# One inference step of a hybrid retention and attention trunk on eight cores: common loads ahead of the role branches, and a shared, quarter-wise start of the first products

### Which function is being tuned?

```python
def _layer(x, c, pos, ret_state, k_buf, v_buf, norm_g, w_ada, b_ada, w_in, sink, w_out):
    mod = jax.nn.silu(c) @ w_ada + b_ada
    shift, scale, gate = jnp.split(mod[:, None, :], 3, axis=-1)
    h = _rmsnorm(x, norm_g) * (1.0 + scale) + shift
    rq, rk, rv, rg, aq, ak, av, ag = _in_proj(h, w_in)
    rq = _rope(rq.astype(jnp.float32), pos)
    rk = _rope(rk.astype(jnp.float32), pos) * (RET_DK ** -0.5)
    ...
        r_out, r_state = _retention_prompt(rq, rk, rv)
    ...
    r_out = _head_norm(r_out).reshape(B, L, RET_WIDTH).astype(x.dtype) * jax.nn.silu(rg)
    ...
        a_out = _swa_prompt(aq, ak, av, sink)
    ...
    a_out = a_out * jax.nn.silu(ag)
    y = jnp.concatenate([r_out, a_out], axis=-1) @ w_out
    x = x + gate * y
    return x, r_state, new_k, new_v
```

### What was edited?

SyncE issues the loads that are the same on all cores (columns, identity, rows and columns of tiles one and two, all modulation pieces, four weight halves, the decay table) before it reads the core's number and branches; ScalarE's tanh, VectorE's silu and GpSimd's constants go ahead of the branches too. The second tile's rows get a buffer of their own. Tile two's S and V steps move behind the modulation: on cores with a prefix they lie, with the second weight's quarters, between and behind the halves of the first product. ScalarE and VectorE each modulate half of the first two tiles. Low parts of the weights become steps of their own (Wl), and the first product of a weight so split waits by quarter.

```diff
@@ Plan.dense
             self.weight_of[block, key] = weight
+            first = "D" not in self.count
+            self.first_dense_of_weight.setdefault(weight, (block, key))
             put("D", (block, key))
+            for step in between_first if first else ():
+                put(*step)
             short_steps()
             put("E", (block, key))
+            for step in behind_first if first else ():
+                put(*step)
@@ Plan._deal
-        for kind, i in (("A", 0), ("A", 1), ("A", 2), ("A", 3), ("S", 0), ("A", 4), ("V", 0), ("A", 5), ("A", 6), ("A", 7), ("S", 1), ("V", 1),
-                        ("M", 0), ("W", 0), ("W", 1), ("P", 0), ("L", 0), ("W", 2), ("W", 3)):
+        for kind, i in (("A", 0), ("A", 1), ("A", 2), ("A", 3), ("S", 0), ("A", 4), ("V", 0), ("A", 5), ("A", 6), ("A", 7), ("M", 0),
+                        ("W", 0), ("W", 1), ("P", 0), ("Wl", 0), ("Wl", 1), ("W", 2), ("W", 3), ("L", 0), ("Wl", 2), ("Wl", 3)):
             put(kind, i)
-        for q in range(4, 8):
-            if self.prefix:
-                put("W", q)
-            else:
+        if self.prefix:
+            between_first = (("S", 1), ("V", 1), ("W", 4), ("W", 5), ("P", 1), ("Wl", 4), ("Wl", 5), ("W", 6), ("W", 7), ("L", 1))
+            behind_first = (("Wl", 6), ("Wl", 7))
+        else:
+            between_first = (("S", 1), ("V", 1), ("P", 1), ("L", 1))
+            behind_first = ()
+            for q in range(4, 8):
                 after(2, "W", q)
-        for kind, i in (("S", 2), ("P", 1), ("L", 1), ("S", 3)):
-            put(kind, i)
-        prepare = [x for x in prepare if x not in self.nth]
+        prepare = [x for x in prepare if x not in self.nth and x not in between_first]
@@ SyncE, ahead of its branches (and taken out of them)
+            any_plan = plans[0]
+            sp.dma_start(cols, mod_cols).then_inc(cols_loaded, 16)
+            sp.dma_start(ident[:, :], ident_tab).then_inc(ident_loaded, 16)
+            sp.dma_start(x_row[:, :], x_rows[0]).then_inc(row_loaded, 16)
+            load_x_cols(any_plan, 0)
+            for r in range(ADA_PIECES):
+                load_ada_piece(r)
+            for q in range(2):
+                load_half(any_plan, q)
+            sp.dma_start(second_row, x_rows[1]).then_inc(second_row_loaded, 16)
+            load_x_cols(any_plan, 1)
+            for q in range(2, 4):
+                load_half(any_plan, q)
+            sp.dma_start(vdec[:, :, :], vdec_tab).then_inc(vdec_loaded, 16)
             on_each_core(sp, program)
@@ SyncE, step S
                         m = key
-                        if m + 1 < M:
+                        nxt = 2 if m == 0 else m + 1
+                        if m != 1 and nxt < M:
                             sp.wait_ge(ssq_done, m + 1)
-                            sp.dma_start(x_row[:, :], x_rows[plan.tile_of_h(m + 1)]).then_inc(row_loaded, 16)
+                            sp.dma_start(x_row[:, :], x_rows[plan.tile_of_h(nxt)]).then_inc(row_loaded, 16)
@@ ScalarE, step P
-                        for k in range(KC):
+                        n_k = 4 if m < SHARED_H else KC
+                        for k in range(n_k):
...
-                        A(hh[:, m % H_RING], x_t[:, m % 2], ACT.Copy).then_inc(h_hi, 1)
+                        A(hh[:, m % H_RING, 0:n_k], x_t[:, m % 2, 0:n_k], ACT.Copy).then_inc(h_hi, 1)
@@ VectorE
+                    elif kind == "P" and key < SHARED_H:
+                        m = key
+                        c = 1 if plan.tile_of_h(m) == SAMPLE else 0
+                        if m == 0:
+                            dve.wait_ge(mod_set, ADA_GROUPS + 1)
+                        dve.wait_ge(*tr_used(plan, "V", m))
+                        for k in range(4, KC):
+                            last = V.tensor_scalar(x_t[:, m % 2, k], x_t[:, m % 2, k], h_scale[:, k, c:c + 1], h_shift[:, k, c:c + 1],
+                                                   ALU.mult, ALU.add)
+                        last.then_inc(late_half_done, 1)
+                        dve.wait_ge(late_half_done, m + 1)
+                        V.tensor_copy(hh[:, m % H_RING, 4:KC], x_t[:, m % 2, 4:KC]).then_inc(late_half_hi, 1)
...
-                    elif kind == "W":
+                    elif kind == "Wl" or kind == "W" and not plan.low_apart(key):
@@ TensorE, steps D and E
+                        by_quarters = plan.low_apart(4 * w) and plan.first_dense_of_weight[w] == key
...
+                        elif kind == "D" and by_quarters:
+                            pe.wait_ge(h_hi, m + 1)
+                            if m < SHARED_H:
+                                pe.wait_ge(late_half_hi, m + 1)
                         elif kind == "D":
                             pe.wait_ge(h_lo, m + 1)
                         if kind == "D":
-                            pe.wait_ge(w_lo, 4 * (w + 1))
+                            if not by_quarters:
+                                pe.wait_ge(w_lo, 4 * (w + 1))
                             z_bank_free(d)
...
                             for i, (a, b) in enumerate(products[:half]):
+                                if by_quarters and i % 2 == 0:
+                                    pe.wait_ge(w_hi if i < KC else w_lo, 4 * w + i % KC // 2 + 1)
                                 mm(z_bank[d % 2][:, 0:n], a, b, start=i == 0, stop=False)
                         else:
                             for i, (a, b) in enumerate(products[half:]):
+                                if by_quarters and i in (0, 2):
+                                    pe.wait_ge(w_lo, 4 * w + 2 + i // 2 + 1)
+                                elif by_quarters and i == 4:
+                                    pe.wait_ge(h_lo, m + 1)
```

More of the change, by code:

```diff
@@ L61 @@
 LATE = 7
+SHARED_H = 2
 LATE_LOADS = 1 + 3 + 1
@@ L89, in __init__ @@
         self.steps, self.nth, self.count = [], {}, Counter()
-        self.weight_of, self.last_dense_of_weight, self.last_dense_of_h = {}, {}, {}
+        self.weight_of, self.last_dense_of_weight, self.last_dense_of_h, self.first_dense_of_weight = {}, {}, {}, {}
         self._deal()
@@ L107, in kv_of, with low_apart @@
         return 0 if key[0] == "halo" else key[1] + self.halo
+    def low_apart(self, q):
+        return ("Wl", q) in self.nth
     def through(self, kind, key):
@@ L343, in build_program @@
         fin_g = sb("fin_g", [P, D])
+        second_row = out_gate[:, :]
         decay = sb("decay", [P, COLS])
@@ L406, in build_program @@
         w_hi, w_lo = sem("w_hi"), sem("w_lo")
-        row_loaded, ssq_done, mean_done, rstd_done, rstd_spread = (sem(n) for n in (
-            "row_loaded", "ssq_done", "mean_done", "rstd_done", "rstd_spread"))
+        second_row_loaded, row_loaded, ssq_done, mean_done, rstd_done, rstd_spread = (sem(n) for n in (
+            "second_row_loaded", "row_loaded", "ssq_done", "mean_done", "rstd_done", "rstd_spread"))
         xt_loaded = [sem(f"xt{i}_loaded") for i in range(2)]
         rope_loaded = [sem(f"rope{i}_loaded") for i in range(H_RING)]
-        h_done, h_hi, h_lo = (sem(n) for n in ("h_done", "h_hi", "h_lo"))
+        h_done, h_hi, h_lo, late_half_done, late_half_hi = (sem(n) for n in ("h_done", "h_hi", "h_lo", "late_half_done", "late_half_hi"))
         dense_done = sem("dense_done")
@@ L583, in program @@
                 M = plan.h_count
-                sp.dma_start(cols, mod_cols).then_inc(cols_loaded, 16)
-                sp.dma_start(ident[:, :], ident_tab).then_inc(ident_loaded, 16)
-                sp.dma_start(x_row[:, :], x_rows[plan.tile_of_h(0)]).then_inc(row_loaded, 16)
                 for kind, key in plan.steps:
[L588 to L596, removed]
+                    if kind == "S":
                         m = key
-                        if m + 1 < M:
+                        nxt = 2 if m == 0 else m + 1
+                        if m != 1 and nxt < M:
                             sp.wait_ge(ssq_done, m + 1)
-                            sp.dma_start(x_row[:, :], x_rows[plan.tile_of_h(m + 1)]).then_inc(row_loaded, 16)
+                            sp.dma_start(x_row[:, :], x_rows[plan.tile_of_h(nxt)]).then_inc(row_loaded, 16)
                         if 2 <= m:
@@ L691, in program @@
                 M = plan.h_count
[L692 to L695, removed]
                 if not plan.halo:
@@ L726, in program @@
                         g.tensor_tensor(f_rstd, f_mean, neg_half[:, 0:1], ALU.pow).then_inc(f_rstd_done, 1)
+            g.memset(c_wide, 0.0).then_inc(wide_set, 1)
+            g.memset(neg_half, -0.5)
+            g.memset(norm_eps, NORM_EPS)
+            g.memset(gn_eps, GN_EPS)
             on_each_core(pool, program)
@@ L735, in program @@
                 M = plan.h_count
-                act.wait_ge(cols_loaded, 16)
-                A(c_th, c_in, ACT.Tanh, scale=0.5).then_inc(c_tanh, 1)
                 seen = Counter()
@@ L741, in program @@
                         m = key
-                        act.wait_ge(row_loaded, 16 * (m + 1))
```

(18 more changed lines are left out.)

### Where does the old version spend its time?

How to read it: one execution, slowest core, us unless ns; L and a number is a source line. 1 busy time by engine, 2 the same in 40 slices (tenths; PEclk the granted TensorE clock), 3 DMA queues, 4 the chain that set the end, 5 groups by cost and what they waited for, 6 DMA issues and landing times.

```text
span 586.4 us, 6705 instructions; the slowest of 8 cores (536.7 to 586.4 us)
## 1 busy us (share of the span) xinstructions
PE 515.1 (88%) x2567; PEld 419.4 (72%) x2567; DVE 243.5 (42%) x331; ACT 228.3 (39%) x462; POOL 30.8 (5%) x83
## 2 busy tenths in 40 slices
PE   0054299999999999999999999999999999799794
PEld 0000188878888888888888888888888887688673
DVE  0000654334344343434334343444444444876813
ACT  0100775543334543345433553345321354452401
POOL 0000011000100000000100001000000000000101
PEclk9999999999999999999999999999999999899978
DMA  1499759843433323233332323333100462426001
GB/s 16 117 322 336 286 173 310 288 157 94 119 96 93 108 79 115 79 113 87 84 110 86 115 78 106 89 95 105 50 1 1 146 235 77 151 91 224 23 15 72
DMA packets 22620, 72.46 MB, mean 124 GB/s; under 512 B 2584, under 2 KB 9248, under 8 KB 19488
## 3 DMA queue, kind: packets, MB, share of 16 engines
q1 hardware_dynamic: 22560, 71.74, 38.1%
HBM read 70.29 MB, written 1.45 MB: 122 GB/s over the span
## 4 chain that ended last, share of the span: by engine, by line
PE 83%; DMA 5%; issue 4%; DVE 3%; ACT 2%; SPq 1%; POOLq 0%; POOL 0%; DVEq 0%; ACTq 0%
PE bank L1139 37%; PE bank L1142 35%; DMA p_t<-in_w_ada 5%; PE bank L1162 5%; PE bank L1091 2%; PE bank L1113 1%; PE bank L1258 1%; DVE wl L903 1%; DMA x_row<-in_x_rows 1%; SPq L584 1%; PE bank L1150 1%; PE bank L1241 1%; ACT x_t L753 1%; ACT p_sb L811 1%; PE bank L1177 0%
## 5 line engine op out<-in xcount | busy, mean ns | idle before, releaser
L753 ACT ACTIVATE x_t<-x_t,small 128x128 f32<-128x128 f32 x256 | 102.1, 481 | 197.4 <-DVE x_t L880 195.7
L1139 PE MATMUL bank<-wh,hh 128*128 128x512 f32 (+1 forms) x600 | 155.6, 402 | 9.2 <-DVE wl L903 8.6
L1142 PE MATMUL bank<-wh,hl 128*128 128x512 f32 (+1 forms) x600 | 145.7, 385 | 0.0
L1139 PEld LDWEIGHTS bank<-wh,hh 128*128 128x128 f32 x600 | 108.0, 192 | 31.0 <-issue 12.0
L1142 PEld LDWEIGHTS bank<-wh,hl 128*128 128x128 f32 x600 | 111.2, 188 | 22.6
L1142 PE MATMUL bank<-wl,hh 128*128 128x512 f32 (+1 forms) x300 | 79.8, 388 | 0.0
L1139 PE MATMUL bank<-wl,hh 128*128 128x512 f32 (+1 forms) x300 | 79.3, 386 | 0.0
L927 DVE TENSOR_TENSOR ret<-bank,vdec 128x512 f32<-128x512 f32 x30 | 20.7, 692 | 126.5 <-PE bank L1142 126.5
L1139 PEld LDWEIGHTS bank<-wl,hh 128*128 128x128 f32 x300 | 55.9, 189 | 12.0
L1142 PEld LDWEIGHTS bank<-wl,hh 128*128 128x128 f32 x300 | 55.2, 188 | 10.9
L861 DVE TENSOR_TENSOR swap<-bank,rope 128x512 f32<-128x512 f32 x34 | 23.5, 691 | 88.3 <-PE bank L1142 88.1
(11 more groups left out here) (119 smaller groups left out, 316.1 us busy)
## 6 DMA issues: line engine op xcount, KB each, us to landing
x_row<-in_x_rows SPq DMA_DIRECT2D x32, 512.0 KB, 3.7
x_t<-in_x_cols SPq DMA_DIRECT2D x32, 512.0 KB, 3.8
stage<-in_w_blocks SPq DMA_DIRECT2D x14, 1024.0 KB, 5.1
ret<-in_w_ada SPq DMA_DIRECT2D x3, 1024.0 KB, 11.8
rx<-in_w_ada SPq DMA_DIRECT2D x3, 1024.0 KB, 9.9
rope<-in_rope_tab SPq DMA_DIRECT2D x32, 96.0 KB, 3.6
h_place<-in_w_ada SPq DMA_DIRECT2D x2, 1024.0 KB, 18.2
p_sb<-in_w_ada SPq DMA_DIRECT2D x2, 1024.0 KB, 18.1
```

Source lines behind the costliest of these rows:

```text
L753: last = A(x_t[:, m % 2, k], x_t[:, m % 2, k], ACT.Identity, bias=h_shift[:, k, c:c + 1], scale=h_scale[:, k, c:c + 1])
L1139: mm(z_bank[d % 2][:, 0:n], a, b, start=i == 0, stop=False)
L1142: last = mm(z_bank[d % 2][:, 0:n], a, b, start=False, stop=i == half - 1)
```

### What were the times without the change?

| | us |
|---|---|
| time, median of 3 runs (lowest, highest) | 589.0 (588.46, 589.11) |
| time of the profiled execution | 588.24 |
| its span, slowest core (core 7) | 586.4 |
| spans of cores 0 to 3 | 585.4, 544.2, 568.0, 585.3 |
| spans of cores 4 to 7 | 536.7, 580.5, 551.4, 586.4 |
| TensorE matmul busy, core 7 | 515.1 (88%) |
| VectorE, ScalarE busy, core 7 | 243.5, 228.3 |

### What was expected?

Core 0's path was taken to set the end: 2, 3.3, 2, 2.1 and 3.5 us make 12.9 us at the first product, about 11 carried to the end; 574.4 plus 1.8 us gave about 576.5 us, range 570 to 583.

### Did it help?

The kernel now needs 1.1% less time.

The changed kernel takes 582.48 us (median of 4 runs, 581.35 to 584.54) against 588.73 us for the kernel before beside it: 6.2 us less. The ratio is 0.9887, with a 95% interval from 0.9857 to 0.9916. The profiled execution took 581.35 us.

The account below looks back on a forecast made before the run.

Parts of the forecast that it names:

- Which core sets the end: Across the eight cores: core 0, falling through its branches and gaining least from hoisted loads, should set the new end.
- The earlier start gives core 0 about 2 us: Core 0's loads, ahead of the first product: issuing them before the branches brings the last modulation piece 2 us earlier.
- One megabyte moved behind is 3.3 us: Core 0's load queue: 1 MB of 10 MB moves behind the last modulation piece, which gains about 3.3 us.
- Tile two off the chain is 2 us: Core 0, before modulation: normalising tile two (1.2 us VectorE, 0.7 us TensorE) leaves the chain, 2 us less.
- Half the modulation and no wait for low parts is 5.6 us: Core 0, modulation to first product: ScalarE's halved modulation saves 2.1 us, not waiting for both low-part steps 3.5 us.
- The restart behind it still gains 11 us, and 11 us are carried to the end: Core 0's restart at 74.77 us gains about 11 us; TensorE's feeding steps keep their order, so 11 us reach the end.
- Core 7, with no second stall, ends near 560: Core 7: hoisting gains some 16 us and more; lacking core 0's second stall, it should end near 560 us.
- branches take four times as long while data streams: Higher cores' branches, fetching code during 14 MB of loads: core 7's first product near 79, time about 595; slower given 0.05.

### Why the time fell, but by half of what was forecast

The forecast was 576.5 us (570 to 583), faster with a chance of 0.92. It came to 582.48 us: faster, inside the range, but 6.2 us instead of 12. That it lies inside the range, by 0.5 us, owes something to luck: about 3 us of core 0's gain in the profiled execution came from TensorE's clock behind two pauses, which the forecast did not count (told at the end of this section). Two of its sums are slightly off as well: 574.4 us plus 1.8 is 576.2, and 10 MB in 34.4 us make 3.4 us for a megabyte.

**Main cause of the 6.2 us.** Two groups of cores tied at the end of the kernel before (core 7 at 586.4 us, core 0 at 585.4, core 3 at 585.3), and the change moves both. The loads ahead of the branches take core 7 (and 3 and 5) out of the end; the shared modulation and the products that wait by quarter bring core 0 forward. Neither part gives the gain alone: with only the loads hoisted the kernel took 586.7 us, about 2 us less than before, with core 0 at an unchanged 585.4; with the loads put back behind the branches and all else kept it took 588.0 us, no gain; with the sharing and the waits by quarter taken out and all else kept it took 589.3 us, no gain. The two parts do not keep to their cores cleanly: with the loads put back core 0 ended at 583.8 us, 4.3 later than in the change, though its first product came only 0.2 us later. TensorE waited 2.4 us there, up to 115.0 us, for a piece of the gate's weights (why this piece landed later is open), and the first of the two clock gains told at the end of this section did not come.

**Which core sets the end: right.** The forecast named core 0, which falls through its branches and so had least to win. It ends at 579.5 us, the next core at 574.8.

**"The earlier start gives core 0 about 2 us": wrong, it gave nothing.** Core 0 issues its first load at 0.75 us instead of 2.69. Yet with only the hoist made, its last modulation piece landed at 37.5 us against 37.0, and with the loads put back behind the branches and all else of the change kept its first product came 0.2 us later (41.36 against 41.13). In the first 10 us core 0 moved 198 GB/s before and 202 GB/s with the loads hoisted: its DMA engines were busy 0.75 of the time instead of 0.55, but hardly more bytes came. That the other cores' loads, which start in the same microseconds now, are the reason is likely, and no run here isolates it.

**"One megabyte moved behind is 3.3 us": right.** The last piece landed at 34.2 us after the whole change and at 37.5 with only the hoist.

**"Tile two off the chain is 2 us": half.** From the landing of the last piece to the start of modulation it went from 5.6 us to 4.6. The spreading product and the scaling of tile two did leave the chain (0.7 and 1.2 us), but the eight matmuls of the last piece took 1.93 us instead of 1.06.

**"Half the modulation and no wait for low parts is 5.6 us": right.** From the start of modulation to the first product it went from 8.0 us to 2.4. In all the first product came 9.45 us earlier instead of 12.9.

**"The restart behind it still gains 11 us, and 11 us are carried to the end": the step that failed most.** The forecast took it that behind the first product TensorE is fed by steps in the same order, and left out when tile three's rows land. Of the 9.45 us core 0 kept 2.4 at the second product, 4.0 at the third, and 2.3 from 93 us to 264. TensorE idled 5.85 us ahead of the second product, which stands behind the small product that spreads tile three's norm. That waits for GpSimd, and GpSimd for ScalarE's square of tile three. Two things hold this square, within 1 us of each other. ScalarE comes to it at 52.44 us, straight from the split of the second weight; and the rows of tile three land at 51.5. SyncE issues the 14 MB of common loads until 25.7 us, needs 5.3 us to read the core's number (1.3 before), and requests these rows only at 31.7; they land 19.8 us later, where the loads of later tiles' rows on the same core took 3.5 to 3.7 us. In the kernel before the rows landed at 51.1 us as well, but there the first product itself started only at 50.6, and the landing held nothing up. The Trainium skill's page "DMA: Bandwidth & Descriptors" (section "Queues, rings and completion order") says that each DMA engine takes the descriptors of a ring in order. The trace agrees: the last of the common loads landed at 49.7 us, and the rows requested behind it at 51.5.

That the square's place and the landing together are the cause is shown by runs, not only read: with the square of tile three moved ahead, without its rows, ScalarE waited for the rows until 51.8 us, the second product stayed at 56.5 us and the time at 582.9. With the rows loaded among the common loads as well, the second product came at 52.75, the third at 66.6, the lead at 190 us rose from 2.3 to 7.0 us, core 0 ended at 576.2 us, and the time was 578.9 (ratio 0.9844, interval 0.9820 to 0.9869, against 0.9887, 0.9857 to 0.9916, of the change; the two intervals just overlap, the stages of core 0 do not leave it in doubt). Early rows with the square left in its place were not run; as ScalarE comes to the square at 52.44 us either way, little is to be expected of that, but it is not shown.

**"Core 7, with no second stall, ends near 560": wrong, it had the stall.** It ended at 569.8 us. Its first product came 25.2 us earlier (47.15 against 72.30), close to the 26 us that an end near 560 asks for. Of these 18.8 us were left at the second product, 16.5 at the third and 16.6 at the end. TensorE idled 4.9 us for the same small product of tile three's norm: SyncE had requested the rows at 52.6 us, they landed at 56.5, and ScalarE came to their square at 58.3, straight from the split of the second weight.

**The forecast's rival, "branches take four times as long while data streams": there in part.** Before, three stretches of 4.0, 5.8 and 5.4 us lay between SyncE's branch instructions on core 7, and core 0, which falls through, showed 0.04 us. With the loads streaming, each of TensorE's three branches on core 7 took 6.9 to 8.6 us instead of 3.3 to 5.9: less than twice as long on the whole, not four times. TensorE of core 7 reached its first piece of work at 27.0 us and ScalarE its first square at 32.7, against 10.2 on core 0. So core 7's first product came at 47.2 us where core 0's came at 41.1, and it cost the time nothing because core 0 ends later anyway. The Trainium skill's page "Runtime: NRT & Kernel Launch" (section "Instruction fetch mechanics") states that a taken branch to a target outside the fetched window makes the engine wait for a DMA fetch of it; the trace agrees with stretches of 4 to 6 us while little was loading on that core.

**What was not foreseen: a slot lost in the preparation.** The square of tile three and of tile four now stand first in the list of preparations, so every later tile is modulated one product later. In the prefix, with two products a tile, this hides; where a core's own tiles begin, one product a tile, cores 1, 2, 4 and 5 lost 8 to 9 us at that place (core 1 went from 6.6 us ahead of the kernel before to 2.7 behind it). With one more preparation step dealt behind the first product they ended 6 to 8 us earlier, with the time unchanged at 582.7, since core 0 sets it. With the loads back behind the branches core 5 went at the same place from 1.4 us ahead of the kernel before to 9.1 behind it, and so ended at 589.9 us.

**What stays open.** Core 0's span fell by 5.9 us, and the lead accounts for 2.3. Most of the rest appears at two places late in the profiled execution where a product follows a pause. Granted clock on core 0 (window, length, busy times of TensorE's matmuls and weight loads, VectorE, ScalarE and GpSimd, then the clock, the DMA engines' busy share and GB/s), before and after:

```profile
266.00:272.00 6.00, 5.55 (x20) 4.56 (x21) 3.33 (x5) 0.60 (x1) 0.00 (x0) 0.72 0.55 165
```

```profile
266.00:272.00 6.00, 6.00 (x30) 4.99 (x29) 2.64 (x5) 1.30 (x3) 0.00 (x0) 1.00 0.52 175
```

The same product behind the same pause of 2.4 us ran its first eight matmuls in 3.64 us before and 2.08 after, which is 1.6 us; at 550 us a product behind a pause of 3.0 us took 6.9 us instead of 8.4. With the square of tile three alone moved, and with the preparation alone moved a slot ahead, core 0 had nearly the same lead (2.4 and 2.0 us) and little of the first of these gains, and its span was 581.4 and 581.5. So about 3 us of core 0's gain in the profiled execution hang on the clock behind two pauses, and no run here controls that.

### What carries over to other kernels?

When several cores tie at the end, look at each core's own chain: a part that helps seven of eight moves the time only as far as the eighth. When loads are pulled ahead, list what was requested behind them, too: here a half-megabyte that a later tile needs waited 20 us behind what was left of 14 MB, and with the place of the step that reads it this gave back most of a 9.45 us lead. Giving it a place in the early queue and the step an earlier place kept 7.0 us. And when a step is moved in a dealt list, count how far ahead the later steps still run at the place where the list is drawn fastest.

### What did the runs show of the hardware?

- A start of the loads 1.9 us earlier on core 0, with all eight cores now loading from the first microsecond, did not make them land earlier: 37.5 us against 37.0, 198 and 202 GB/s in the first 10 us, 331 and 332 GB/s from 10 to 37 us.
- Under streaming loads the engines of a core behind three taken branches began their work at 27.0 us (TensorE) and 32.7 us (ScalarE); with the loads behind the branches, in the kernel before, ScalarE's first instruction of the program on that core came at 15.35 us.
- A half-megabyte load requested at 31.7 us behind 14 MB landed after 19.8 us, at 51.5; in the kernel before, requested at 25.7 us, it landed at 51.1. Alike loads later on the same core took 3.5 to 3.7 us.
- Three taken branches on one core's TensorE took 3.3 to 5.9 us each while little was loading on that core and 6.9 to 8.6 us each while it loaded at full stream (181 GB/s in the first 10 us, 330 GB/s from 10 to 37); SyncE of core 0 read the core's number in 1.3 us ahead of its loads and in 5.3 us behind them.
- After pauses of 2.4 us, the granted clock of core 0 was 0.72 in one kernel (a mix of its two levels, 1.2 and 2.4 GHz) and 1.00 in the other over 6 us of like work.
